# Query and key projections of an attention layer computed with tokens on partitions, rotated there, and then transposed

## The diff under test

The four groups of queries and keys become `natural`: weights moving, results with tokens on partitions. ScalarE evicts them, scaled by the norm's factor as a column (`rbn`), into `qkn`, which lies where the other branch's keys and values come later; its group 2 therefore waits until the queries and keys have been read. The tables of cosine and sine are made as 2 x 16 columns with tokens on partitions, and the positions are loaded as two columns. VectorE rotates in place, in twelve operations of 256 columns each, for all heads at once; then TensorE transposes 32 blocks of 128 x 128 and ScalarE copies them to `mq` and `mk`. The eight products with a permutation matrix, GpSimd's eight multiplications by the cosine and VectorE's sixteen operations on 512 columns go away. The rotation's lane is opened after group 3 instead of after group 5.

```diff
-            by_act = name[0] in ("gate_a", "gate_b", "pp", "pg") or name in (("moba", 4), ("moba", 5))
+            by_act = name[0] in ("moba", "gate_a", "gate_b", "pp", "pg")
...
-                               "pg") or name in (("moba", 4), ("moba", 5))
+                               "pg", "moba")
...
-        rope_c, rope_s, ang, tmpa, posi = al(256), al(256), al(256), al(256), al(256)
+        rope_c, rope_s, ang, tmpa, posi = [two(al(256)[:, 0:n]) for n in (32, 32, 32, 32, 2)]
+
+        qkn = [two(ar[:, 2048 * i:2048 * i + 2048]) for i in (1, 2)]
...
+            def factors():
                 yield [(dve_step, ("rb", 0))]
...
             def rope():
-                yield [(act_step, "cos")]
+                yield [(act_step, "cos")] + [evicted(("moba", g)) for g in range(4)]
+                yield [(dve_step, "rotated")]
+                pe.wait_ge(dve_step, "rotated")
                 for i in range(8):
-                    buf, g = (mq, mk)[i // 4], 2 * (i // 4) + i % 4 // 2
-                    pe.wait_ge(*evicted(("moba", g)))
-                    b = banks.take(pe, ("rope", i))
-                    mms([(two(b), C("perm"), buf[:, 2 * (i % 4):2 * (i % 4) + 2, :], True, True)], ("rope", i))
+                    src, b = qkn[i // 4], banks.take(pe, ("rope", i))
+                    trs([(b[:, 256 * j + 128 * t:256 * j + 128 * t + 128], src[:, t, 128 * h:128 * h + 128])
+                         for j, h in enumerate((2 * (i % 4), 2 * (i % 4) + 1)) for t in range(2)], ("rope", i))
                     yield
 
             def moba(w):
-                yield [(dve_step, ("rope", 7))]
-                pe.wait_ge(dve_step, ("rope", 7))
+                yield [(act_step, ("rope", 7)), evicted(("moba", 5))]
+                pe.wait_ge(act_step, ("rope", 7))
...
+            def rope():
+                yield
+                yield
+                for i in range(8):
+                    a.wait_ge(pe_step, ("rope", i))
+                    a.act((mq, mk)[i // 4][:, 2 * (i % 4):2 * (i % 4) + 2, :], two(banks.at(("rope", i))), ACT.Copy).then_inc(
+                        act_step, ("rope", i))
+                    banks.give(("rope", i), act_step, ("rope", i))
+                    yield
...
-            def evict_v(g):
-                ps = psum(("moba", g))
+            def evict_moba(g):
+                ps, dst = psum(("moba", g)), (*qkn, mv)[g // 2]
                 a.wait_ge(tile_done, end["moba", g])
                 a.wait_ge(dve_step, "rbn")
                 for t in range(2):
-                    a.act(mv[:, t, 512 * (g - 4):512 * (g - 4) + 512], ps[:, 512 * t:512 * t + 512], ACT.Copy,
+                    a.act(dst[:, t, 512 * (g % 2):512 * (g % 2) + 512], ps[:, 512 * t:512 * t + 512], ACT.Copy,
                           scale=rbn[:, t:t + 1]).then_inc(act_step, ("evict", ("moba", g)) if t else None)
...
+                if g == 2:
+                    a.wait_ge(pe_step, ("rope", 7))
...
-                v.copy(ang, posi.bitcast(I32)).then_inc(dve_step)
-                v.ts(ang, ang, C("invf"), None, ALU.mult).then_inc(dve_step)
+                v.copy(tmpa[:, :, 0], posi.bitcast(I32)[:, :, 0]).then_inc(dve_step)
+                for t in range(2):
+                    v.ts(ang[:, t, :], C("invf"), tmpa[:, t, 0:1], None, ALU.mult).then_inc(dve_step)
                 angle(rope_s, 0.0, "sin")
...
-            def evict_qk(g):
-                evict_scaled(("moba", g), (mq, mk)[g // 2][:, 4 * (g % 2):4 * (g % 2) + 4, :])
-                yield
...
-                for i in range(8):
-                    buf = (mq, mk)[i // 4]
-                    v2 = buf[:, 2 * (i % 4):2 * (i % 4) + 2, :]
-                    v.wait_ge(pe_step, ("rope", i))
-                    v.wait_ge(act_step, "cos")
-                    v.tt(two(mt2), two(banks.at(("rope", i))), bc(rope_s, 2), ALU.mult).then_inc(dve_step, ("ropes", i))
-                    banks.give(("rope", i), dve_step, ("ropes", i))
-                    v.wait_ge(pool_step, ("rope", i))
-                    v.tt(v2, two(mt1), two(mt2), ALU.add).then_inc(dve_step, ("rope", i))
-                    yield
+                v.wait_ge(act_step, "cos")
+                cos, sin = [a.unsqueeze(2).to_broadcast([128, 2, 8, 16]) for a in (rope_c, rope_s)]
+                t1, t2 = [a[:, 0:256].rearrange("p (t h d) -> p t h d", t=2, h=8) for a in (mt1, mt2)]
+                for i in range(2):
+                    v.wait_ge(*evicted(("moba", 2 * i + 1)))
+                    x1, x2 = [qkn[i].rearrange("p t (h d) -> p t h d", h=8)[:, :, :, o:o + 16] for o in (0, 16)]
+                    v.tt(t1, x1, sin, ALU.mult).then_inc(dve_step)
+                    v.tt(t2, x2, sin, ALU.mult).then_inc(dve_step)
+                    v.tt(x1, x1, cos, ALU.mult).then_inc(dve_step)
+                    v.tt(x2, x2, cos, ALU.mult).then_inc(dve_step)
+                    v.tt(x1, x1, t2, ALU.subtract).then_inc(dve_step)
+                    v.tt(x2, x2, t1, ALU.add).then_inc(dve_step, "rotated" if i else None)
+                yield
...
-            def rope():
-                yield
-                p.wait_ge(loaded["con2"], 0)
-                p.wait_ge(loaded["par"], 0)
-                p.wait_ge(act_step, "cos")
-                for i in range(8):
-                    buf, g = (mq, mk)[i // 4], 2 * (i // 4) + i % 4 // 2
-                    p.wait_ge(*evicted(("moba", g)))
-                    if i:
-                        p.wait_ge(dve_step, ("rope", i - 1))
-                    p.tt(two(mt1), buf[:, 2 * (i % 4):2 * (i % 4) + 2, :], bc(rope_c, 2), ALU.mult).then_inc(pool_step, ("rope", i))
-                    yield
...
-                if name in (("moba", 4), ("moba", 5)):
+                if kind == "moba":
                     until((dve_step, "rbn"))
+                elif name == ("gdn", 2):
+                    until((act_step, ("rope", 7)), (dve_step, ("rb", 0)))
...
-            lanes[2].append(drive("tables"))
+            lanes[2] += [drive("factors"), drive("tables")]
             for g in range(6):
                 group(("moba", g))
-            lanes[0].append(rope_then_moba())
+                if g == 3:
+                    lanes[0].append(rope_then_moba())
             advance("natural_x")
...
+    a["positions"] = np.ascontiguousarray(np.asarray(inputs["positions"]).reshape(2, 128).T)
```

More of the change, by code:

```diff
@@ L35 @@
 _at = 0
-for _n, _k in (("ident", 128), ("ones", 128), ("eps", 2), ("bones", 128), ("perm", 128), ("utri", 256),
+for _n, _k in (("ident", 128), ("ones", 128), ("eps", 2), ("bones", 128), ("utri", 256),
                ("lv", 6 * 128), ("nm0", 128), ("nm0t", 128), ("cm", 128), ("reset", 256),
-               ("rcnt", 64), ("invf", 1), ("csel", 32), ("osel", 32), ("hsel", 128), ("cmat", 128)):
+               ("rcnt", 64), ("invf", 16), ("csel", 32), ("osel", 32), ("hsel", 128), ("cmat", 128)):
     CON[_n] = (_at, _k)
@@ L54, in constants @@
     put("bones", (i[:, None] // 64 == i[None, :] // 64))
[L56 to L60, removed]
     strict = (i[:, None] < i[None, :]).astype(np.float32)
@@ L89, in constants @@
     f = (np.float32(500000.0) ** (-np.arange(16, dtype=np.float32) / np.float32(16))).astype(np.float32)
[L90 to L93, removed]
+    put("invf", f[None, :])
     return c
@@ L1108, in pair @@
                 yield
-            progs = {"weights": weights(), "con2": constants_in(), "tables": tables(), "rope": rope(), "decays": decays(),
+            progs = {"weights": weights(), "con2": constants_in(), "tables": tables(), "factors": factors(), "rope": rope(), "decays": decays(),
                      ("finish", 0): finish_in()}
@@ L1261, in moba @@
                 yield
-                a.wait_ge(dve_step, ("rope", 7))
                 for h in range(w, 8, 2):
@@ L1690, in scalar_program @@
             progs |= {("finish", n): finish(n) for n in range(1, 5)}
-            progs |= {("epi", ("moba", g)): evict_v(g) for g in (4, 5)} | {("moba", w): moba(w) for w in range(2)}
+            progs |= {("epi", ("moba", g)): evict_moba(g) for g in range(6)} | {"rope": rope()} | {("moba", w): moba(w) for w in range(2)}
             progs |= {("heads", i): heads(i) for i in range(2)} | {("gdn", w): gdn(w) for w in range(2)}
@@ L2335, in vector_program @@
             progs |= {("finish", n): finish(n) for n in range(1, 5)}
-            progs |= {("epi", ("moba", g)): evict_qk(g) for g in range(4)} | {("moba", w): moba(w) for w in range(2)}
+            progs |= {"factors": factors()} | {("moba", w): moba(w) for w in range(2)}
             progs |= {("heads", i): heads(i) for i in range(2)} | {("gdn", w): gdn(w) for w in range(2)}
@@ L2487, in pair @@
                 yield from inverse(("pair", c), inv, G[:, :, 1, 0, :], (dve_step, ("G", c, 3)), None, masks)
-            progs = {"boot": boot(), "rope": rope(), "open_second": open_second()}
+            progs = {"boot": boot(), "open_second": open_second()}
```

(4 more changed lines are left out.)

## The computation

```python
h = rms_norm(x, ln1[l])
proj = h @ w_in[l]                       # 256 x 2048 times 2048 x 11280
qkv_a, beta_a, decay_a, z_a, qkv_b, gate_a, gate_b = split_columns(proj)
y_a = gated_deltanet(qkv_a, beta_a, decay_a, z_a, ...) @ w_branch_a[l]
q_b, k_b, v_b = jnp.split(qkv_b, 3, axis=-1)          # 1024 columns each
q_b = partial_rope(q_b.reshape(B, S, 8, 128), positions)
k_b = partial_rope(k_b.reshape(B, S, 8, 128), positions)
y_b = moba_attention(q_b, k_b, v_b.reshape(shp)).reshape(B, S, 1024) @ w_branch_b[l]
x = x + (sigmoid(gate_a) * y_a + sigmoid(gate_b) * y_b) @ w_out[l]
...

def partial_rope(x, positions):
    half = ROPE_DIM // 2                              # 16
    inv_freq = ROPE_THETA ** (-jnp.arange(half, dtype=jnp.float32) / half)
    ang = positions.astype(jnp.float32)[..., None] * inv_freq
    cos = jnp.cos(ang)[:, :, None, :]
    sin = jnp.sin(ang)[:, :, None, :]
    xr = x[..., :ROPE_DIM].astype(jnp.float32)
    x1, x2 = xr[..., :half], xr[..., half:]
    rot = jnp.concatenate([x1 * cos - x2 * sin, x2 * cos + x1 * sin], axis=-1).astype(x.dtype)
    return jnp.concatenate([rot, x[..., ROPE_DIM:]], axis=-1)
```

## The kernel as it stood

| what | value |
| --- | --- |
| median of 3 runs | 2878.07 us (2876.27 to 2879.27) |
| the profiled execution: its own time / its span | 2877.43 / 2875.6 us |
| TensorE busy | 2797.9 us (97%) |
| VectorE busy | 1897.8 us (66%) |
| ScalarE busy | 1493.3 us (52%) |
| GpSimd busy | 161.3 us (6%) |
| share of the chain that ended last: TensorE / VectorE / ScalarE | 84% / 7% / 4% |
| mean granted TensorE clock | 0.989 |

### Profiler output for the unedited kernel

One profiled execution on the slowest core, in us unless ns is written; L12 is line 12 of the kernel. 1 busy time (PEld: TensorE's weight loads), 2 busy tenths in 40 slices (PEclk: granted clock), 3 DMA queues, 4 the chain that ended last, 5 costly groups with the idle time before them and its releaser, 6 DMA issues.

```text
span 2875.6 us, 40645 instructions
## 1 busy us (share of the span) xinstructions
PE 2797.9 (97%) x16324; PEld 2445.5 (85%) x16324; DVE 1897.8 (66%) x2237; ACT 1493.3 (52%) x2026; POOL 161.3 (6%) x131
## 2 busy tenths in 40 slices
PE   8999999999999999999999998989999999999998
PEld 8988987888888888888888997877788888888886
DVE  6467765555668777777777676666666666666665
ACT  5346555544455545455546565545544444444464
POOL 1010111000000000000000022111000000000000
PEclk9999999999999999999999999999999999999999
DMA  6544443466666666666665532222555565555554
GB/s 221 186 154 145 153 123 114 136 196 187 184 195 185 194 191 195 190 189 187 190 192 177 187 125 69 94 74 92 177 190 191 186 196 192 187 196 191 192 169 161
DMA packets 133820, 485.47 MB, mean 169 GB/s; under 512 B 14944, under 2 KB 16352, under 8 KB 133120
## 3 DMA queue, kind: packets, MB, share of 16 engines
q1 hardware_dynamic: 133632, 482.87, 53.1%
HBM read 480.71 MB, written 2.10 MB: 168 GB/s over the span
## 4 chain that ended last, share of the span: by engine, by line
PE 84%; DVE 7%; ACT 4%; issue 3%; DMA 1%; POOL 0%; DVEq 0%; ACTq 0%; SPq 0%; POOLq 0%
PE psm L193 77%; PE psb L193 6%; ACT ar L209 2%; DVE ar L231 2%; DVE ar L221 1%; PE psb L196 1%; DMA raw<-in_w_in 1%; DVE slo L221 1%; ACT shi L209 1%; DVE x L221 1%; DVE gs L231 0%; DVE ar L235 0%; ACT L209 0%; DVE gf L221 0%; POOL ar L221 0%
## 5 line engine op out<-in xcount | busy, mean ns | idle before, releaser
L221 DVE TENSOR_TENSOR slo<-raw,shi 128x1024 fp32r<-128x1024 f32 (+1 forms) x901 | 1119.4, 1247 | 629.7 <-ACT shi L209 627.1
L209 ACT ACTIVATE shi<-raw 128x1024 fp32r<-128x1024 f32 (+1 forms) x901 | 945.8, 1053 | 1012.4 <-PE psm L193 811.6
L193 PE MATMUL psm<-shi,gs 128*128 128x512 f32 x2016 | 645.4, 394 | 0.8 <-ACT ar L209 0.8
L193 PE MATMUL psm<-hs,shi 128*128 128x512 f32 (+1 forms) x2528 | 564.1, 347 | 0.0
L193 PE MATMUL psm<-gs,shi 128*128 128x256 f32 (+2 forms) x2592 | 550.2, 330 | 12.5 <-DVE slo L221 11.9
L193 PEld LDWEIGHTS psm<-gs,shi 128*128 128x128 f32 (+1 forms) x2592 | 431.8, 191 | 51.3 <-DVE slo L221 12.5
L193 PEld LDWEIGHTS psm<-hs,shi 128*128 128x128 f32 x2528 | 427.5, 190 | 47.6 <-issue 0.6
L193 PE MATMUL psm<-shi,hs 128*128 128x512 f32 x1408 | 450.3, 393 | 3.9 <-DVE hs L221 2.9
L193 PEld LDWEIGHTS psm<-shi,gs 128*128 128x128 f32 x2016 | 380.3, 189 | 80.0 <-issue 1.6
L193 PE MATMUL psm<-slo,gs 128*128 128x512 f32 x1008 | 393.9, 391 | 0.0
L193 PE MATMUL psm<-gs,slo 128*128 128x256 f32 (+1 forms) x1808 | 366.5, 284 | 0.0
(11 more groups left out here) (185 smaller groups left out, 1712.2 us busy)
## 6 DMA issues: line engine op xcount, KB each, us to landing
raw<-in_w_in SPq DMA_DIRECT2D x240, 512.0 KB, 3.6
raw<-in_w_up SPq DMA_DIRECT2D x176, 512.0 KB, 4.2
raw<-in_w_ffn_up SPq DMA_DIRECT2D x128, 512.0 KB, 4.1
raw<-in_w_ffn_down SPq DMA_DIRECT2D x128, 512.0 KB, 3.3
raw<-in_w_down SPq DMA_DIRECT2D x88, 512.0 KB, 4.0
raw<-in_w_out SPq DMA_DIRECT2D x64, 512.0 KB, 3.9
raw<-in_w_ple_gate SPq DMA_DIRECT2D x32, 512.0 KB, 4.1
raw<-in_w_branch_b SPq DMA_DIRECT2D x16, 512.0 KB, 3.6
```

The costliest lines, as they stand in the source:

```text
L193: return self.issued(self.eng and self.eng.matmul(out, lhs, rhs, start=start, stop=stop, skip_group_check=True), cost)
L209: return self.issued(self.eng and self.eng.activation(out, in_, fn, scale=scale, **kw), cost)
L221: return self.issued(self.eng and self.eng.tensor_tensor(out, a, b, op), self.cost(out))
```

## Timing with the edit

Run time stayed within half a per cent, down by 0.21%.

The changed kernel takes 2872.29 us (median; 2867.09 to 2874.57), against 2877.98 us for the kernel before in the same comparison: a ratio of 0.9979, 95% interval 0.9972 to 0.9986. That is 5.7 us less, where 8.8 were forecast. The time lies within the stated range; "faster by over 0.2%", the likeliest of the three forecasts, is only just met, and the interval reaches to both sides of 0.998. The profiled execution has a span of 2871.6 us, 4.0 under that of the kernel before. A second comparison gave 0.9980 (0.9971 to 0.9989).

The account below looks back on a forecast made before the run. TensorE was taken as the bound: 4.3 to 5.7 us from wider products and net 4.6 from permutation products replaced by transposes, less 0.5 to 1 given back, made 8 to 10 us less: 2869.3 us, between 2862.5 and 2876.

Parts of the forecast that it names:

- faster by over 0.2%: Whole kernel: time falls by more than 0.2%, chance 0.74; within 0.2% had 0.19 and slower 0.07.
- The wider products: Queries and keys on TensorE: 6 products of 512 columns replace 12 of 256 per step, 4.3 to 5.7 us less.
- The permutation products: On TensorE's path: eight products of 0.87 us go, 7.0 us, plus 1.1 us the engine lost in their stretch.
- The transposes: On TensorE, in place of the permutation products: 32 transposes at 0.22 / 2 us add 3.5 us.
- The burst on VectorE: Twelve rotation operations, 5.1 us in one burst, delay the weights' low halves; 0.5 to 1 us given back.
- Nothing for the attention's earlier start: Attention starts earlier, but the delta rule behind it waits for its own convolutions; counted as nothing.
- Nothing for the start: First group, partly made while the kernel waits for weights: only a smaller product saving considered, no loss counted.
- Nothing behind the gates: Late in the kernel, past the gates: the prediction had no term there, counted as 0.

## Looking back

### Why the prediction was right in its range and wrong in its parts

The time came out 5.7 us lower (2872.3 against 2878.0 us), where 8 to 10 were forecast. Weight tiles are counted from 1: tiles 1 to 8 are the first group of the queries, 9 to 32 the other queries and the keys, 33 to 48 the values, tile 49 is `bd`, 50 to 97 are `gdn`, and 129 lies among the gates.

The main cause of the measured gain: at the place of the permutation products TensorE spends 8.3 us less, and it pays 3.8 us for 32 transposes; the wider products win 3.9 us, and 3.7 us come later, while the attention runs. Taking the rotation wholly out of the kernel before won 8.5 us between the tiles 33 and 129, the change 8.1. The totals are nearly the same, but not their places: without the rotation all 8.5 us were won at the permutation products.

The main cause why the gain is 5.7 us and not more: the first group's eviction now needs the norm's factors as a column, which forces TensorE's in-order queue through the end of the norm before the ninth weight tile, 5.0 us later than before (4.1 in a second trace). With that eviction put off, so that nothing of the norm was forced, the changed kernel took 2859.3 us, 17.6 under the kernel before on the same chip; this also freed a wait that the kernel before has.

That the time lies in the range is partly luck. Three parts of several microseconds each were counted as nothing, and they partly cancel: 5.0 us lost at the start, 3.7 won while the attention runs, 3.1 lost late in the kernel.

Step by step:

**The wider products.** Forecast: 12 products of 256 columns at 116.5 ns against 6 of 512 at 218.2 ns, 4.3 to 5.7 us less in all. The size was close: 4.2 us. ScalarE makes one high half for each tile that TensorE ends, in the kernel before (ScalarE's timeline: start, duration, engine, what, idle before it):

```profile
83.15 1.06 ACT L209 ACTIVATE shi<-raw 128x1024 fp32r<-128x1024 f32 x1 [1.82 <-PE psm L193]
86.03 1.06 ACT L209 ACTIVATE shi<-raw 128x1024 fp32r<-128x1024 f32 x1 [1.82 <-PE psm L193]
```

and in the changed one:

```profile
85.83 1.06 ACT L201 ACTIVATE shi<-raw 128x1024 fp32r<-128x1024 f32 x1 [1.66 <-PE psm L185]
88.55 1.06 ACT L201 ACTIVATE shi<-raw 128x1024 fp32r<-128x1024 f32 x1 [1.66 <-PE psm L185]
```

2.88 and 2.72 us for one tile: 2.88 / 24 = 120.0 ns for 256 columns, 2.72 / 12 = 226.7 ns for 512. Dividing 12 us by the number of products in the stretch had given both 3 to 4% too low, since products that only reach into the stretch are counted too (100.0 and 52.9 fit, 103 and 55 are listed); the saving for one step was taken as 89 ns and is 80. The saving is 0.16 us a tile, 3.9 us over the 24 tiles of the last three groups; the first group, with TensorE waiting for weights between, brought 0.3.

**The permutation products.** Forecast: 7.0 us and 1.1 us of idle time go. Measured from tile 48 to 49: 7.0 us less, already net of the score products of two heads (1.3 us), which the changed kernel runs there and the kernel before behind tile 49. That makes 8.3 us against 8.1. Right.

**The transposes.** Forecast 3.5 us for 32. Measured 3.8, in TensorE's part of the chain:

```profile
125.18 3.17 PE psb L188 x28
...
128.38 0.66 PE psb L188 x4
```

**The burst on VectorE.** Forecast: 5.1 us in one go, 0.5 to 1 us given back. VectorE's timeline shows the burst, and the three low halves that it had delayed right behind it:

```profile
117.99 5.54 DVE L213 TENSOR_TENSOR ar<-ar 128x256 f32<-128x256 f32 x12
123.44 3.49 DVE L213 TENSOR_TENSOR slo<-raw,shi 128x1024 fp32r<-128x1024 f32 x3
```

TensorE lost nothing to it: it was busy 11.97 of 12 us from 120 to 132, and tiles 33 to 48 cost the transposes and no more. Four buffers of halves at 2.72 us each were enough for 5.5 us of delay, so this term was 0 and not 0.5 to 1.

**Nothing for the attention's earlier start.** Forecast: the attention starts earlier, but the delta rule waits for its own convolutions, so nothing is won. A start alone indeed won nothing: with the rotation left out of the kernel before, the attention's first products ran at 156.4 us instead of 174.4, and from tile 49 to 129 nothing was won but the 1.3 us of products moved ahead of tile 49. But the forecast of nothing for that stretch failed, for the better: the changed kernel, whose attention starts at 164.6 us, wins another 5.0 us there, of which 1.3 are the moved products, so 3.7. With the rotation's lane opened after the values again it kept 1.7 us of them (not counting the transposes, which then fall behind tile 49), and the kernel then took 0.9990 of the time before, in place of 0.9979. The 1.7 us aren't settled, nor is by what the early lane wins the other 2; they may lie in how the small steps happen to fall between the products.

**Nothing for the start.** This is the step that failed for the worse. I treated the first group as one in which the weights are awaited, and looked only at what its products cost; I didn't look at what its eviction needs. In the kernel before the eviction multiplies by a row that VectorE's reciprocal makes, and TensorE goes on with the weights meanwhile. A column of factors has to be transposed by TensorE, behind the reciprocal: a wait of 2.5 us that TensorE serves in order, in front of products whose operands lay ready. With the same transposes forced early and nothing else changed, the kernel before took 2879.9 us against 2876.9 on the same chip (ratio 1.0009, 1.0000 to 1.0018) and ended the ninth tile 3.4 us later; with only these transposes freed the changed kernel took 2868.5 us against 2871.3 on the same chip. The rest of the 5.0 us is a sum of squares that comes 1.5 us later in the new order, and a stretch of 3.3 us at half clock behind the idle one. That matmuls keep their order and are never passed by later ones is also what the Trainium skill states ("TensorE: Matmul & The Clock Gate", Part 3, "The mechanism"). The trace agrees: 6.4 and 2.5 us of waiting, with the weights' products behind.

**Nothing behind the gates.** The last 3.1 us lost lie between tiles 491 and 611, long after the change. The order of the instructions on each engine is the same in both kernels there. The trace shows a short stretch at half clock in the changed kernel, which the kernel before did not have; the line above it is the stretch just ahead:

```profile
1653.90:1657.30 3.40, 2.67 (x23) 2.13 (x21) 1.87 (x2) 1.69 (x2) 0.00 (x0) 1.00 0.52 182
1657.40:1660.60 3.20, 3.20 (x16) 3.20 (x17) 2.30 (x5) 2.95 (x7) 0.60 (x1) 0.50 0.32 115
```

It came in both executions of the changed kernel that were profiled, and in that with only the transposes of the factors freed, but not in those with the rotation's lane opened late or with the first eviction put off. It costs about 2 us (tiles 537 to 543: from -6.8 to -4.7). It does not explain all: the kernel before with the transposes of the factors forced early, which has no such stretch, gave back 1.8 us between the same tiles. What brings these losses is open; no experiment was made on them.

The sum by the first trace (start, wider products, transposes, permutation products, the stretch with the attention, the late loss; the burst at nothing): +5.0 - 3.9 + 3.8 - 8.3 - 3.7 + 3.1 = -4.0 us, where the forecast said 0 - 5 + 3.5 - 8.1 + 0 + 0, and 0.75 for the burst, about -8.8. The profiled execution of the changed kernel was one of its slower ones; by the medians the gain is 5.7 us.

### What to carry to other kernels

When a result's layout is turned, ask what form its scale factor must now have and which engine makes that form: a tiny transpose in an in-order queue can wait for a whole chain of other engines, with ready work behind it. At the start of a kernel, keep every product that hangs on a reduction out of the way of the main stream until something really needs it; here the first group's eviction came six tiles later at no cost to TensorE (full from 24 to 60 us), since there is a second place in PSUM. And in an already full kernel, compare the two traces by the end of each unit of main work: the difference curve shows gains and losses that cancel, which the totals hide.

### What was not expected of the hardware

TensorE's clock turned short waits into longer ones. The four products of the norm's sum took 1.73 us at full clock and 3.56 us, at a granted clock of 0.50, when TensorE had stood idle for 6.4 us before them; and after a stretch with 0.74 us of work in 3.20, 3.3 us of full work were done at 0.50. These stretches agree with what the Trainium skill states ("TensorE: Matmul & The Clock Gate", Part 1, "What's actually happening"): the array is at 1.2 GHz by default, and activity releases it. The half-clock stretch at 1657 us came behind a much shorter wait: 0.73 us, with TensorE busy for 2.67 of the 3.40 us ahead of it. With the rotation's lane opened late, a wait of 0.85 us at the same place, 2.65 of 3.50 us busy, left the clock at 1.00.

Twelve operations of VectorE on strided views with 16 neighbouring columns took 424 ns for 256 columns each, no more than its one subtraction on 256 contiguous columns in the same stretch of the changed kernel (424 ns) and the operations of another kind in the kernel before (426 ns).
